# A decoder block on eight cores: forget chains divided, one more landing place for weights, and the first two loads reordered

**Profiler page.** One profiled execution on the slowest core, in us unless ns is written; L12 is line 12 of the kernel. 1 busy time (PEld: TensorE's weight loads), 2 busy tenths in 40 slices (PEclk: granted clock), 3 DMA queues, 4 the chain that ended last, 5 costly groups with the idle time before them and its releaser, 6 DMA issues.

```text
span 421.4 us, 5226 instructions; the slowest of 8 cores (417.4 to 421.4 us)
## 1 busy us (share of the span) xinstructions
PE 408.0 (97%) x1962; PEld 338.9 (80%) x1962; DVE 306.5 (73%) x335; ACT 241.8 (57%) x270; POOL 8.7 (2%) x24
## 2 busy tenths in 40 slices
PE   8999999999999999998999999999999999999994
PEld 7788878888887888886888888898788788887783
DVE  2894356676869947789697445384889998888893
ACT  3981223435576726684645235445779687677762
POOL 2000002100000001000000000000000000000000
PEclk9999999999999999999999999999999999999998
DMA  7961116667667538785564164696999999999931
GB/s 200 319 234 47 51 50 151 174 185 226 184 196 221 164 100 215 236 219 179 175 224 154 62 184 139 185 297 200 344 313 295 347 341 336 307 335 333 342 133 51
DMA packets 25000, 88.97 MB, mean 211 GB/s; under 512 B 2960, under 2 KB 3088, under 8 KB 24976
## 3 DMA queue, kind: packets, MB, share of 16 engines
q1 hardware_dynamic: 23904, 85.23, 64.5%
q0 software_dynamic: 928, 3.15, 3.2%
q10 hardware_dynamic: 144, 0.26, 0.2%
HBM read 88.10 MB, written 0.53 MB: 210 GB/s over the span
## 4 chain that ended last, share of the span: by engine, by line
PE 79%; DMA 10%; DVE 4%; issue 2%; ACT 2%; SPq 0%; ACTq 0%; DVEq 0%
PE proj L1463 12%; PE proj L1465 11%; PE proj L1467 11%; PE proj L1412 5%; PE proj L1414 5%; PE proj L1416 5%; DMA raw<-w_stream 5%; DMA late_raw<-w_stream 4%; PE proj L1342 3%; PE proj L1343 3%; PE proj L1344 3%; PE ps_b L1509 3%; DMA raw<-x_t 2%; PE ps_b L1343 2%; PE ps_a L1343 2%
## 5 line engine op out<-in xcount | busy, mean ns | idle before, releaser
L531 ACT CAST w_hi<-raw 128x1024 fp32r<-128x1024 f32 x77 | 80.5, 1048 | 90.7 <-PE proj L1467 35.7
L803 DVE TENSOR_TENSOR w_lo<-raw,w_hi 128x1024 fp32r<-128x1024 f32 x77 | 93.0, 1221 | 46.5 <-ACT w_hi L531 46.3
L803 DVE TENSOR_TENSOR late_split<-late_raw,late_split 128x1024 fp32r<-128x1024 f32 x33 | 39.9, 1218 | 0.0
L531 ACT CAST late_split<-late_raw 128x1024 fp32r<-128x1024 f32 x33 | 34.4, 1052 | 6.8 <-DMA late_raw<-w_stream 6.8
L1412 PE MATMUL proj<-h_hi,w_hi 128*128 128x512 f32 x112 | 35.9, 402 | 0.0
L1414 PE MATMUL proj<-h_lo,w_hi 128*128 128x512 f32 x112 | 34.6, 390 | 0.0
L1416 PE MATMUL proj<-h_hi,w_lo 128*128 128x512 f32 x112 | 34.6, 390 | 0.0
L1463 PE MATMUL proj<-w_hi,h_hi 128*128 128x512 f32 x96 | 30.2, 395 | 1.9 <-DVE w_lo L803 1.9
L803 DVE TENSOR_TENSOR late_split<-late_raw,w_hi 128x1024 fp32r<-128x1024 f32 x22 | 26.8, 1220 | 4.4 <-ACT w_hi L531 4.3
L1465 PE MATMUL proj<-w_lo,h_hi 128*128 128x512 f32 x96 | 29.7, 390 | 0.0
L1467 PE MATMUL proj<-w_hi,h_lo 128*128 128x512 f32 x96 | 29.6, 389 | 0.0
(11 more groups left out here) (287 smaller groups left out, 814.0 us busy)
## 6 DMA issues: line engine op xcount, KB each, us to landing
raw<-w_stream SPq DMA_DIRECT2D x98, 512.0 KB, 5.0
late_raw<-w_stream SPq DMA_DIRECT2D x55, 512.0 KB, 10.5
x_apart<-x_t SPq DMA_DIRECT2D x4, 512.0 KB, 9.9
raw<-x_t SPq DMA_DIRECT2D x3, 512.0 KB, 9.7
raw<-x_t SPq DMA_DIRECT2D x2, 256.0 KB, 5.5
spatial<-w_spatial POOLq DMA_DIRECT2D x1, 512.0 KB, 6.8
hgrn_g<-rows POOLq DMA_DIRECT2D x1, 512.0 KB, 7.5
mixed<-rows POOLq DMA_DIRECT2D x1, 512.0 KB, 6.7
```

Source lines behind the costliest of these rows:

```text
L531: nc.scalar.copy(w_hi[h][:], raw[slot][:]).then_inc(w_hi_ready, 1)
L803: nc.vector.tensor_tensor(lo[:], src[:], f32(hi[:]), ALU.subtract).then_inc(w_lo_ready, 1)
```

**Timings so far.**

- median of 3 executions: 423.88 us (423.51 to 425.65)
- the profiled execution: 423.09 us
- its span, slowest core: 421.4 us (cores 417.4 to 421.4)
- PE busy: 408.0 us, 97%
- DVE busy: 306.5 us, 73%
- ACT busy: 241.8 us, 57%
- PE waits for `w_lo` (line 803): 2.4 us in 3 waits, longest 1.7
- PE waits for the low half of the first tile (line 809): 1.0 us in 1 wait
- PE waits for `late_split`, from DVE and from ACT: 1.0 and 0.7 us
- 512 KB tile, issue to landing (`raw`, `late_raw`): 5.0 and 10.5 us

**Computes.**

```
h = RMSNorm(x) * g
u, v, q, f, i, g, ga, gb = split(h @ W_in)              # eight projections of 1024
y_a = (GELU(u) * (W_s LN(GELU(v)) + b)) @ W_A           # spatial gating, chunks of 128
F   = lb + (1 - lb) * sigmoid(f);  S_t = diag(F_t) S_{t-1} + (1 - F_t)^T i_t
y_b = (RMSNormHead(S_t^T q_t) * silu(g)) @ W_B          # 8 heads of 128
x = x + (sigmoid(ga) * y_a + sigmoid(gb) * y_b) @ W_out
x = x + (silu(RMSNorm(x) @ W_gate) * (RMSNorm(x) @ W_up)) @ W_down
return RMSNorm(x)
```

**Change tried.** Four things. (1) There are seven landing places instead of six. (2) The small `vectors` load goes out on ScalarE's queue, behind the first half of the first weight tile, instead of at the head of SP's. (3) The second half of the first weight tile is loaded and split ahead of the second tile of x, and the first value stage's second step waits for the low part of x only after its two products with the high part. (4) The chains of heads 2 to 6 are divided: the two bound operations stay where they were, the scan and the difference come at a later step.

```diff
-RAW_SLOTS, HI_SLOTS = 6, 4
+RAW_SLOTS, HI_SLOTS = 7, 4
-FIRST_SPLITS = [("w0", 0), ("x0", 0), ("x0", 1), ("x", 1), ("w0", 1), ("x", 2), ("w", 1), ...
+FIRST_SPLITS = [("w0", 0), ("x0", 0), ("x0", 1), ("w0", 1), ("x", 1), ("x", 2), ("w", 1), ...
@@ block.sync
-            sp.dma_start(vecs[:], vectors).then_inc(vec_loaded, 16)
@@ block.scalar
             act.dma_start(halved(raw[raw_slot(0)], 0), halved(w_stream[0], 0)).then_inc(w0_loaded[0], 16)
+            act.dma_start(vecs[:], vectors).then_inc(vec_loaded, 16)
@@ block.vector
             def forget(h):
+                forget_gates(h)
+                forget_keys(h)
+            def forget_gates(h):
                 f = fgt[h % 2]
                 dve.wait_ge(f_sig, h + 1)
                 ...
+            def forget_keys(h):
+                f = fgt[h % 2]
                 dve.wait_ge(f_ready, h + 1)
                 ...
                 elif at == ("g", 3):
-                    forget(2)
+                    forget_gates(2)
+                elif at == ("F3", 2):
+                    forget_keys(2)
                 elif at == ("ga", 2):
-                    forget(3)
+                    forget_gates(3)
+                elif at == ("F4", 1):
+                    forget_keys(3)
                 elif at == ("v", 2):
-                    forget(4)
+                    forget_gates(4)
+                elif at == ("F5", 1):
+                    forget_keys(4)
                 elif at == ("u", 4):
-                    forget(5)
+                    forget_gates(5)
+                elif at == ("F6", 3):
+                    forget_keys(5)
                 elif at == ("gb", 3):
-                    forget(6)
+                    forget_gates(6)
+                elif at == ("F7", 2):
+                    forget_keys(6)
@@ block.tensor, value_step
                 if half == 0:
                     pe.wait_ge(h_hi_ready, k + 2)
-                    pe.wait_ge(h_lo_ready, k + 2)
+                    if k > 1:
+                        pe.wait_ge(h_lo_ready, k + 2)
...
+                if half == 0 and k == 1:
+                    for c, tok in chunks:
+                        nc.tensor.matmul(v_bank(c), h_hi[:, k, tok], hi[:, w], start=False, stop=False)
+                    for c, tok in chunks:
+                        nc.tensor.matmul(v_bank(c), h_hi[:, k, tok], lo[:, w], start=False, stop=False)
+                    pe.wait_ge(h_lo_ready, k + 2)
+                    for c, tok in chunks:
+                        last = nc.tensor.matmul(v_bank(c), h_lo[:, k, tok], hi[:, w], start=False, stop=False)
+                    last.then_inc(tiles_done, 1)
+                    return
```

More of the change, by code:

```diff
@@ L167 @@
 X_SLOT = RAW_SLOTS + len(LATE_RAW)
-FIRST_SPLITS = [("w0", 0), ("x0", 0), ("x0", 1), ("x", 1), ("w0", 1), ("x", 2), ("w", 1), ("x", 3), ("x", 4), ("w", 2),
+FIRST_SPLITS = [("w0", 0), ("x0", 0), ("x0", 1), ("w0", 1), ("x", 1), ("x", 2), ("w", 1), ("x", 3), ("x", 4), ("w", 2),
                 ("x", 5), ("x", 6), ("w", 3), ("x", 7)]
 FIRST = 4
-LOADS = [("w", 0), ("x", 0)] + [_l for _l in FIRST_SPLITS[3:] if _l[0] != "w0"] + [("w", _t) for _t in range(FIRST, N_TILES)]
+LOADS = [("w", 0), ("x", 0)] + [_l for _l in FIRST_SPLITS if _l[0] not in ("w0", "x0")] + [("w", _t) for _t in range(FIRST, N_TILES)]
 STREAM = FIRST_SPLITS[1:] + [("w", _t) for _t in range(FIRST, N_TILES)]
@@ L1333, in value_step @@
                     pe.wait_ge(h_hi_ready, k + 2)
-                    pe.wait_ge(h_lo_ready, k + 2)
+                    if k > 1:
+                        pe.wait_ge(h_lo_ready, k + 2)
                 hi, lo = w_hi[hi_slot(t)], w_lo(t)
+                chunks = [(c, slice(P * c, P * c + P)) for c in range(KC)]
+                w = slice(H * (k % 2), H * (k % 2) + H)
                 def product(c, k):
@@ L1340, in product @@
                         wait_bank(c)
-                    tok, w = slice(P * c, P * c + P), slice(H * (k % 2), H * (k % 2) + H)
+                    tok = chunks[c][1]
                     nc.tensor.matmul(v_bank(c), h_hi[:, k, tok], hi[:, w], start=(k == 0), stop=False)
```

**Outcome.** The edit saved 0.65% of the run time.

| | before | changed |
|---|---|---|
| median of 6 executions each | 424.98 us (423.51 to 425.65) | 421.36 us (420.21 to 423.03) |
| ratio, 95% interval | | 0.9935 (0.9914 to 0.9955) |
| span of the 8 cores in the profiled execution | 417.4 to 421.4 us, mean 419.7 | 414.9 to 419.0 us, mean 417.4 |
| slowest core | core 6 | core 5 |

The kernel became faster by 0.65%, which is 2.8 us by the ratio. The waits of the middle and of the end went as hoped, but the head, which was to gain, lost. Executions in which cores ran at a lower granted clock from some point on are left out of the ratios; the last two kernels of the experiments had only such ones (0.87 to 0.94 from 270 us on), so of them only the heads are compared.

The account below looks back on a forecast made before the run. TensorE was taken to bound the kernel, busy 408.0 of 421.4 us, so only its idle stretches could be won: 1.0 + 0.2 + 1.4 + 1.2 = 3.8 us, from 423.9 to 420.1 us, range 417.9 to 422.6.

Parts of the forecast that it names:

- the head: Start of the kernel: second half tile loaded and split ahead takes about 1.0 us off, x's earlier start 0.2.
- the forget chains: Head 5's scan and difference delay a weight split; divided, the split comes 3.1 us earlier, 1.4 us counted of 1.7 lost.
- an earlier start of x: At the head: x's first half starts earlier, adding at most 0.3 us because warm-up products run until 6.6; 0.2 counted.
- The reordering: At the head: second half tile ahead of x's second tile removes TensorE's 1.03 us wait for its low part; about 1.0 us.
- The seventh place: At the end, DMA share 1.00: one more place filled ahead is worth up to about 1.55 us; 1.2 counted.
- the strongest way to the other side: At the end: 2 to 3 us won upstream return as waits for late tiles; time 424.5 us; chance of slower 0.04.

Follow-up runs that it names:

- the last two kernels of the experiments: Changed kernel with vectors ahead of the half tile on ScalarE's queue; changed kernel with vectors on SP's queue and old order of first loads. Only heads compared, no ratio.

**Why the prediction was right, and where it was wrong.**

**The main cause.** The kernel became 0.65% faster (ratio 0.9935), because the forget chains were divided (2.1 us in the middle, measured by making them whole again: 192.0 us against 189.9) and because of a seventh landing place (1.0 us, mostly at the end, measured by taking it away). Against this stands the head, which lost 2.1 us to the smallest part of the change, the move of the 20 KB vectors load to ScalarE's queue. With that load alone put back on SP's queue the kernel took 419.24 us and the ratio was 0.9883 instead of 0.9935.

**The total** was forecast as 3.8 us less, 420.1 us; measured were 421.36 us and 2.8 us less by the ratio (3.6 by the medians). Direction and range held, but not by three right terms. Read by stretches, means over the cores, the head was forecast 1.2 us shorter and became 1.4 longer; the middle 1.4 shorter and became 2.3 shorter; the end 1.2 shorter and became 1.5 shorter. A miss of 2.6 us at the head was made up for 1.2 us by two terms that were counted too low, and it is in part luck that the total still fell within the range.

**The head was the step that failed.** The prediction took 1.0 us off for the second half of the first tile, loaded ahead of x's second tile, and 0.2 for an earlier start of x. It gave the vectors' move no price. The vectors now stood behind 256 KB on their queue, and SP's loads of x went out at the same moment. They landed 5.0 to 7.6 us after their issue instead of 2.4 to 3.1. ScalarE needs them to scale x, so the first product came at 8.4 us on average instead of 6.7, and five of eight cores, which had stood idle for 2.0 to 2.6 us, then ran for more than 3 us at a granted clock near 0.5 and lost another 1.6 us, which is 1.0 us on the mean of the eight. Between the first product and the turn of the first keys 1.3 us of waiting went. These three give the 1.4 us. A load in the second place of a queue, with other loads beside it, could not be priced like one at the head, nor at nothing.

The Trainium skill, page "DMA: Bandwidth & Descriptors", section "Issuing engines are not separate DMA queues", says that transfers started by different engines run on the same 16 DMA engines and interleave. The traces agree: in the changed kernel the two queues moved 0.16 and 0.17 MB in the microsecond from 3.5 us on, and the 256 KB half tile took 5.0 us to land instead of 2.7. By the same section of the Trainium skill, issuing from several engines only saves the time that the issue itself takes. Here that was 0.4 us of SP's, and the first product came 1.7 us later.

**The reordering** of the first loads was forecast at 1.0 us, and 0.2 with it for x, and was worth about half of that. With the vectors put back on SP's queue the turn of the first keys came 0.6 us earlier than in the kernel before, and with the old order restored on top of that it came 0.7 us later again, on six cores, from one execution each on two chips. The step that was mis-sized is the wait that comes in its place: x's second tile now lands behind the half tile, and TensorE waited up to 1.4 us for it. In the changed kernel the reordering shows no gain behind the first product. The three cores that kept the full clock took 72.6 us from there to the turn of the first keys, 1.2 us less than the same cores before; but in the kernel before with nothing but the vectors moved, and so with the old order, the cores at full clock took 72.6 us too. With a late first product TensorE waited for none of the tiles behind it, in either order.

**The forget chains** were forecast at 1.4 us and gave 2.1 us. The mechanism was right: with whole chains both waits for low parts came back on all eight cores, 1.3 or 1.4 us near 197 us and 0.2 near 135. The forecast was read from the slowest core, where the larger wait was 1.7 us, and left out the smaller one. The other half microsecond of the 2.1 stands in no wait of the profile, and what it is stays open.

**The seventh place** was forecast at 1.2 us at the end and was worth 0.75 us there and 0.3 in the middle. The end as a whole became 1.5 us shorter. Of the other 0.75 us, 0.4 go with the late head: with the vectors back on SP's queue, and so an earlier head, the end was longer by that much. The last 0.3 us are assigned to nothing. The kernel before, with nothing but the vectors moved, had a head 2.2 us later and an end 0.9 us shorter. So what the prediction named as the strongest way to the other side, that time won upstream comes back as waits for late tiles, does exist, at two to four tenths of what is won in these single executions: putting the vectors back won 2.1 us at the head and gave 0.4 us back at the end. It was too weak to turn the sign. That it works through the time that the transfers get is the likely reason and isn't shown for each core: one core whose keys of head 7 were turned no later than before had an end 2.7 us shorter. In the changed kernel TensorE waited for no turned keys, with 0.1 us to spare in the slowest core; with six places and the vectors on SP's queue it waited up to 0.7 us for them.

**What to carry to other kernels.**

Price every load that moves, the smallest too: what counts is not its bytes alone but what stands ahead of it on its queue, what is in flight beside it, and who waits for it first. Ask also what it holds up: with the 20 KB put ahead of the half tile on ScalarE's queue the vectors were there in time, but the half tile was split at 6.9 us or later, and the first product came at 8.3 us or later. Here both were in time only with the small load at the head of one queue and the half tile at the head of the other. A saving ahead of a stretch that is bound by transfers may not be kept in full: read the stretches apart, by marks that both kernels have, before adding terms up. And before a shorter stretch is put down to a change, look for it in a kernel without that change: the 72.6 us above came with either order of the loads.

**What the runs showed of the hardware.**

- A small load at the head of a queue goes with a slow start of the large load behind it. In the first 3 us the queue with the vectors (20 KB) at its head moved 165 packets and 0.06 MB, the other 137 packets and 0.26 MB (kernel before); with the vectors ahead of the half tile it was 104 packets and 0.02 MB against 127 and 0.25. With large loads on both queues they moved 0.16 and 0.17 MB in 1 us. The same half tile was split from 3.5 to 5.1, 4.7 to 6.5 or 6.9 to 8.9 us on, with the vectors on the other queue, behind it, or ahead of it. Which large load was issued 0.4 us ahead changed along with this and was not run apart.
- In the changed kernel TensorE fell to a granted clock near 0.5 after waits of 2.0 to 2.6 us behind its warm-up products (five cores) and kept 1.00 after waits from none to 1.7 us (three cores). The price was 1.6 us, nearly as much as the wait. In the kernel before with only the vectors moved, one core kept 1.00 after a wait of 3.5 us, so the length of the wait does not decide it alone.
- The 20 KB load took 2.4 to 3.1 us at the head of SP's queue (kernel before), 5.0 to 7.6 behind 256 KB on ScalarE's (changed kernel).
